# Stacked rows of the new tokens' v and k: block transposes and a DRAM scratch in place of TensorE transposes

## The chip, the core and the metric

The kernel runs on one core of a Trainium2 chip. The metric is the device time of one execution in microseconds; the median of several runs is given. The core's engines run side by side, each with its own queue of instructions: TensorE (matmuls into PSUM banks), VectorE, ScalarE, GpSimd, and SyncE, which only issues transfers. They meet at semaphores. A wait holds everything that stands behind it in its engine's queue.

## The reference, cut to what is computed

One decoder layer for 256 prompt tokens and 64 new tokens (8 samples of 8). The part that matters here is the gated linear attention branch. For each new sample `b` and head `h` the state takes the new tokens in:

```
q, k, v = projections of x                      # 4 heads, q and k 128 wide, v 256 wide
k_d = k * exp(b_last - b)                       # k with its decay to the block's end
S_new[b, h] = decay * S_old[b, h] + k_d[b, :, h].T @ v[b, :, h]      # sum over the 8 tokens
```

All projections are products with weights of 2048 rows. The prompt's own state is a product of the same kind over 256 tokens.

## The kernel before

Activations lie with features on the 128 partitions and the T = 320 tokens (256 prompt, 64 new) along the row. Each weight "step" makes 128 output features from two weight units of 512 KB. A float32 product is made of three products in a rounded format: ScalarE rounds the weights to `w_hi` (line 343), VectorE subtracts to get `w_lo` (line 637), and TensorE runs 48 matmuls (lines 1141 to 1143). Weights come through four buffers in turn: SyncE loads a unit when the `w_lo` of the unit before it in that buffer is done, and both splits run two steps ahead of TensorE. After a step VectorE reads its PSUM bank (`gate_input`, line 807; TensorE may start step s only when step s-2 is read), and ScalarE makes a sigmoid of it (line 403).

The order is written out by hand. Each engine has a loop over the steps, with extra work hung onto step number t. The change lies in the eight steps S_ZB (t = 0 to 7), in which the gates of the attention branch are projected. In them, besides the weight work:

- VectorE makes `v_t` and `v_ts`, v with tokens on the partitions, by 40 block transposes of 32x256 (`v_to_tokens`, line 814), 4, 4, 8, 8, 8 and 8 of them at the end of t = 0 to 5 (`VT_STEPS`). TensorE waits for all 40 (`vt_ready`) before the prompt's state at t = 6 (line 1287).
- For `S_new`, TensorE needs v and k of each sample and head as rows of tokens in a stack of 32: 4 copies of 8 tokens, so that one matmul over 32 rows (line 1299) sums the products of the high and low parts. At t = 1 ScalarE rounds the parts into `v_x` and `k_x` (lines 439, 442), VectorE subtracts the low parts (lines 839, 842), at t = 5 TensorE turns 16 + 8 blocks of 128x128 into PSUM (`stack_rows`, line 1230), and ScalarE copies them to `vx_t` and `kx_t` at t = 5 and 6 (line 407). The next eight steps (S_VA) use them, from the second on.

Of the kernel before, what the change touches and what calls it, by code (L numbers as in the profile page):

```python
# [24 lines left out]
P = 128  # L25
# [14 lines left out]
BLK = 32  # L40
# [60 lines left out]
def build(nc, A, O):  # L101
    ctx = ExitStack()
    with ctx:
# [49 lines left out]

        v_x = at("v_stacked", M0 + 4 * slot, [P, DEC_B, DV // P, HB, 4, DEC_L])
        k_x = at("k_stacked", M0 + slot, [P, DEC_B, HB, 4, DEC_L])
        o_sb = at("o", M0 + 2 * slot, [P, KE, T])
# [100 lines left out]
        vt_ready = sem("vt_ready")  # L257
        x_hi_parts, x_lo_parts = sem("stacked_rounded"), sem("stacked_split")
        xt_done, xt_copied = sem("stacked_transposed"), sem("stacked_copied")
        ps_done, ps_copied = sem("prompt_state_done"), sem("prompt_state_copied")  # L260
# [22 lines left out]
        out_ready, out_stored = sem("out_ready"), sem("out_stored")  # L283
        dve_own, act_own, pool_own = sem("dve_own"), sem("act_own"), sem("pool_own")

        block = ctx.enter_context(nc.Block())
# [36 lines left out]
        def _(act):  # L323
# [93 lines left out]
            for t, s in enumerate(range(S_ZB, S_VA)):  # L417
# [17 lines left out]
                if t == 1:  # L435

                    for n in (0, 2):
                        for i in range(2):
                            act.activation(v_x[:, :, i, :, n, :].bitcast(F32R), new_tokens(v_sb[:, i::2, :]), ACT.Copy)\
                               .then_inc(x_hi_parts, 1)  # L440
                    for n in (0, 1):
                        act.activation(k_x[:, :, :, n, :].bitcast(F32R), new_tokens(k_dec), ACT.Copy)\
                           .then_inc(x_hi_parts, 1)
                    act.wait_ge(kdt_done, 1)
                    copy_banks(kd_t[:].rearrange("p c n -> p (c n)"), (4, 5), P, kdt_copied)
                if t == 5:
                    act.wait_ge(xt_done, 1)
                    copy_banks(vx_t[:].rearrange("p b n -> p (b n)"), (4, 5, 6, 7), P, xt_copied)
                if t == 6:
                    act.wait_ge(xt_done, 2)  # L450
                    copy_banks(kx_t[:].rearrange("p b n -> p (b n)"), (2, 3), P, xt_copied)
                    act.wait_ge(ps_done, 1)
                    copy_banks(st[:].rearrange("p h n -> p (h n)"), (4, 5), P, ps_copied)
                    act.wait_ge(ps_copied, 2)
                    act.dma_start(O["st_prompt"].rearrange("h d v -> d h v"), st[:]).then_inc(st_stored, 16)
# [165 lines left out]
        def _(dve):  # L621
# [180 lines left out]
            def gate_input(s, n):  # L802
# [4 lines left out]
                acc_t.up(dve.tensor_tensor(tmp[:, s % 2, :], bank[s % 2][:, 0:T], r, ALU.mult))  # L807

            def v_to_tokens(n):

                ct, pf = n // 4, n % 4
                dst = v_t[:, ct // 4, :] if ct < SEQ // BLK else v_ts
                rows = slice(BLK * (ct % 4), BLK * (ct % 4) + BLK)
                dve.transpose(dst[rows, :].rearrange("p (i f) -> p i f", f=P)[:, :, BLK * pf:BLK * pf + BLK],
                              v_sb[BLK * pf:BLK * pf + BLK, :, BLK * ct:BLK * ct + BLK]).then_inc(vt_ready, 1)

            for t, s in enumerate(range(S_ZB, S_VA)):
# [16 lines left out]
                if t == 1:  # L834

                    dve.wait_ge(x_hi_parts, 6)
                    for n in (1, 3):
                        for i in range(2):
                            dve.tensor_tensor(v_x[:, :, i, :, n, :].bitcast(F32R), new_tokens(v_sb[:, i::2, :]),
                                              v_x[:, :, i, :, 0, :], ALU.subtract).then_inc(x_lo_parts, 1)  # L840
                    for n in (2, 3):
                        dve.tensor_tensor(k_x[:, :, :, n, :].bitcast(F32R), new_tokens(k_dec), k_x[:, :, :, 0, :],
                                          ALU.subtract).then_inc(x_lo_parts, 1)
                if t == 0:
# [289 lines left out]
        def _(pe):  # L1134
# [91 lines left out]

            def stack_rows(x, banks):

                for c in range(4 * len(banks)):
                    m = pe.transpose(bank[banks[c // 4]][:, P * (c % 4):P * (c % 4) + P], x[:, P * c:P * c + P], ident)  # L1230
                m.then_inc(xt_done, 1)

            def o_prompt(n):
# [10 lines left out]
            for t, s in enumerate(range(S_ZB, S_VA)):  # L1244
# [24 lines left out]
                if t == 1:  # L1269
# [4 lines left out]
                    m.then_inc(kdt_done, 1)  # L1274
                if t == 5:
                    pe.wait_ge(x_lo_parts, 6)
                    pe.wait_ge(kdt_copied, 2)
                    pe.wait_ge(att_copied, 7)
                    stack_rows(v_x[:].rearrange("p b i h n t -> p (b i h n t)"), (4, 5, 6, 7))
                    stack_rows(k_x[:].rearrange("p b h n t -> p (b h n t)"), (2, 3))  # L1280
                if t == 6:

                    pe.wait_ge(xt_copied, 4)
                    pe.wait_ge(vt_ready, 4 * T // BLK)
# [24 lines left out]
            for c, s in enumerate(range(S_VA, S_ZA)):  # L1309
# [4 lines left out]
                if c == 1:  # L1314
                    pe.wait_ge(xt_copied, 6)
                    pe.wait_ge(ps_copied, 2)
# [227 lines left out]
```

## Time and profile before

| | us |
|---|---|
| median of 3 runs | 971.73 (971.57 to 973.02) |
| the profiled execution's own time | 971.83 |
| its span, first to last instruction | 970.1 |
| TensorE busy in it | 963.7 |
| VectorE / ScalarE / GpSimd busy | 552.9 / 401.2 / 106.6 |

The 1.7 us between the profiled execution's time and its span lie around the instructions. Times in the rows are microseconds from the start of the span. TensorE's busy time overlaps itself, since matmuls are pipelined; what a group of matmuls costs is read from the start of its first to the start of what follows.

### The profile page before, as it was taken

The numbers are of one execution on the slowest core, as the hardware profiler recorded it, in microseconds if no ns is written. First come the engines' busy times: TensorE is split into PE (matmuls) and PEld (weight loads), VectorE is DVE, ScalarE is ACT, GpSimd is POOL, SyncE is SP. The second block draws the span as 40 slices with busy tenths as digits, with TensorE's granted clock in tenths as the row PEclk, the third lists the DMA queues.
The fourth block names the chain that finished last, engine by engine and source line by source line (L and its number), as shares of the span: only waits on it lengthen the run. The fifth ranks groups of instructions, "written<-read, shape, count | busy, mean of one in ns | idle before, by whom it ended". The sixth has DMA issues, their size and how long they took to land.

```text
span 970.1 us, 17380 instructions
## 1 busy us (share of the span) xinstructions
PE 963.7 (99%) x6652; PEld 950.8 (98%) x6652; DVE 552.9 (57%) x751; ACT 401.2 (41%) x496; POOL 106.6 (11%) x102
## 2 busy tenths in 40 slices
PE   9999999999999999999999999999999999999998
PEld 7999999999999999999999999999999999999998
DVE  7757658536785687545444454544445444696443
ACT  7445344432252434444434344443433322464331
POOL 0000001011133462000000000000002333200000
PEclk9999999999999999999999999999999999999999
DMA  9535434475754344444444444444447444336541
GB/s 349 192 110 173 151 115 148 149 241 194 240 159 137 110 145 157 152 152 151 148 155 145 146 147 146 151 151 152 151 151 267 148 145 149 129 131 213 172 159 41
DMA packets 52902, 155.77 MB, mean 161 GB/s; under 512 B 6208, under 2 KB 17280, under 8 KB 52864
## 3 DMA queue, kind: packets, MB, share of 16 engines
q1 hardware_dynamic: 39392, 139.70, 43.2%
q10 hardware_dynamic: 13472, 15.53, 4.7%
q8 instruction: 27, 0.44, 0.2%
q14 instruction: 11, 0.09, 0.0%
HBM read 147.61 MB, written 7.60 MB: 160 GB/s over the span
## 4 chain that ended last, share of the span: by engine, by line
PE 98%; DMA 1%; ACT 1%; DVE 0%; SPq 0%; issue 0%; ACTq 0%; DVEq 0%
PE bank L1141 29%; PE bank L1143 29%; PE bank L1142 29%; PE bank L1424 1%; PE bank L1418 1%; PE bank L1421 1%; PE bank L1195 1%; PE bank L1204 1%; PE bank L1198 1%; DMA state_dec<-in_s 1%; DMA x_sb<-in_x_t 0%; PE bank L1167 0%; PE bank L1169 0%; PE bank L1168 0%; PE bank L1364 0%; PE bank L1305 0%
## 5 line engine op out<-in xcount | busy, mean ns | idle before, releaser
L637 DVE TENSOR_TENSOR w_lo<-w_raw,w_hi 128x1024 fp32r<-128x1024 f32 x252 | 315.4, 1257 | 352.2 <-ACT w_hi L343 184.5
L1141 PE MATMUL bank<-x_hi,w_hi 128*128 128x320 f32 x1216 | 378.2, 311 | 0.0
L1143 PE MATMUL bank<-x_hi,w_lo 128*128 128x320 f32 x1216 | 375.9, 309 | 0.0
L1142 PE MATMUL bank<-x_lo,w_hi 128*128 128x320 f32 x1216 | 375.9, 309 | 0.0
L343 ACT ACTIVATE w_hi<-w_raw 128x1024 fp32r<-128x1024 f32 x148 | 155.7, 1058 | 271.2 <-PE bank L1143 251.5
L1141 PEld LDWEIGHTS bank<-x_hi,w_hi 128*128 128x128 f32 x1216 | 228.2, 188 | 2.4 <-issue 1.6
L1142 PEld LDWEIGHTS bank<-x_lo,w_hi 128*128 128x128 f32 x1216 | 228.3, 188 | 0.2
L1143 PEld LDWEIGHTS bank<-x_hi,w_lo 128*128 128x128 f32 x1216 | 228.3, 188 | 0.0
L542 ACT ACTIVATE w_hi<-w_raw 128x1024 fp32r<-128x1024 f32 x96 | 101.7, 1059 | 104.9 <-PE bank L1143 104.9
L1142 PE MATMUL bank<-m_lo,w_hi 128*128 128x320 f32 x448 | 138.5, 309 | 0.0
L1141 PE MATMUL bank<-m_hi,w_hi 128*128 128x320 f32 x448 | 138.5, 309 | 0.0
L1143 PE MATMUL bank<-m_hi,w_lo 128*128 128x320 f32 x448 | 138.5, 309 | 0.0
L1143 PEld LDWEIGHTS bank<-m_hi,w_lo 128*128 128x128 f32 x448 | 84.1, 188 | 0.0
L1142 PEld LDWEIGHTS bank<-m_lo,w_hi 128*128 128x128 f32 x448 | 84.1, 188 | 0.0
L1141 PEld LDWEIGHTS bank<-m_hi,w_hi 128*128 128x128 f32 x448 | 84.1, 188 | 0.0
L1123 POOL TENSOR_TENSOR sig<-mo 128x320 f32<-128x320 f32 x1 | 1.6, 1635 | 362.0 <-DVE mo L982 362.0
L1143 PE MATMUL bank<-ya_hi,w_lo 128*128 128x320 f32 x128 | 39.6, 309 | 0.0
L1142 PE MATMUL bank<-yb_lo,w_hi 128*128 128x320 f32 x128 | 39.6, 309 | 0.0
L1143 PE MATMUL bank<-yb_hi,w_lo 128*128 128x320 f32 x128 | 39.6, 309 | 0.0
L1141 PE MATMUL bank<-ya_hi,w_hi 128*128 128x320 f32 x128 | 39.6, 309 | 0.0
L1141 PE MATMUL bank<-yb_hi,w_hi 128*128 128x320 f32 x128 | 39.6, 309 | 0.0
L1142 PE MATMUL bank<-ya_lo,w_hi 128*128 128x320 f32 x128 | 39.6, 309 | 0.0
(231 smaller groups left out, 935.8 us busy)
## 6 DMA issues: line engine op xcount, KB each, us to landing
w_raw<-in_w_units SPq DMA_DIRECT2D x259, 512.0 KB, 3.3
state_dec<-in_s ACTq DMA_DIRECT2D x8, 512.0 KB, 6.1
out_st_dec<-state_dec ACTq DMA_DIRECT2D x8, 512.0 KB, 4.2
h<-in_x_t ACTq DMA_DIRECT2D x4, 640.0 KB, 6.2
out_y<-pe_out ACTq DMA_DIRECT2D x16, 160.0 KB, 2.5
x_sb<-in_x_t SPq DMA_DIRECT2D x7, 320.0 KB, 8.4
w_raw<-in_w_units ACTq DMA_DIRECT2D x2, 256.0 KB, 4.1
out_st_prompt<-state ACTq DMA_DIRECT2D x1, 512.0 KB, 2.9
```

What stands on the lines that cost most here:

```text
L343: act.activation(whi[:, q], raw[:, q], ACT.Copy).then_inc(hi_ready, 1)
L542: act.activation(whi[:, q], raw[:, q], ACT.Copy).then_inc(hi_ready, 1)
L637: dve.tensor_tensor(wlo[:, q], raw[:, q], whi[:, q].bitcast(F32), ALU.subtract).then_inc(lo_ready, 1)
L1141: pe.matmul(acc, h, hi[:, k0 + k, :], start=first and k == 0, stop=False)
L1142: pe.matmul(acc, h, lo[:, k0 + k, :], start=False, stop=False)
L1143: m = pe.matmul(acc, l, hi[:, k0 + k, :], start=False, stop=last and k == UK - 1)
L1195: pe.matmul(bank[n][:, 0:T], whi[:, c % 4, w, :], xhi[:, k, :], start=k == 0, stop=False)
L1198: pe.matmul(bank[n][:, 0:T], whi[:, c % 4, w, :], xlo[:, k, :], start=False, stop=False)
L1204: m = pe.matmul(bank[n][:, 0:T], wlo[:, c % 4, w, :], xhi[:, k, :], start=False, stop=k == KX - 1)
L1418: pe.matmul(bank[PG_BANKS[n]][:, 0:T], whi[:, c % 4, w[n], :], mhi[:, k, :], start=k == 0, stop=False)
L1421: pe.matmul(bank[PG_BANKS[n]][:, 0:T], whi[:, c % 4, w[n], :], mlo[:, k, :], start=False, stop=False)
L1424: m = pe.matmul(bank[PG_BANKS[n]][:, 0:T], wlo[:, c % 4, w[n], :], mhi[:, k, :], start=False, stop=k == KX - 1)
```

## The change

The stacked rows are made without TensorE. VectorE block-transposes k of the new tokens too (`k_to_tokens`, eight transposes at t = 1), and takes the new tokens' part of v first of the 40, at t = 0 and 1. At t = 2 ScalarE rounds `v_ts` and the new `k_ts` (64 token rows) into `v_parts` and `k_parts`, and VectorE subtracts the low parts. At t = 3 ScalarE issues eight stores of these parts to a scratch in DRAM, each part twice, in the order of the stack; at t = 4 and 5 it waits until all stores have landed and issues eight loads, two heads at each step, 32 rows of DRAM each, to `vx_t` and `kx_t`. TensorE waits for the loads (`rows_loaded`) where it waited for the PSUM copies. The transposes, their waits, the roundings and subtractions on the old layout and the PSUM copies go. TensorE's waits for `kdt_copied` and `att_copied` move from t = 5 to t = 6.

```diff
                 if t == 1:
-                    for n in (0, 2):
-                        for i in range(2):
-                            act.activation(v_x[:, :, i, :, n, :].bitcast(F32R), new_tokens(v_sb[:, i::2, :]), ACT.Copy)\
-                               .then_inc(x_hi_parts, 1)
-                    for n in (0, 1):
-                        act.activation(k_x[:, :, :, n, :].bitcast(F32R), new_tokens(k_dec), ACT.Copy)\
-                           .then_inc(x_hi_parts, 1)
                     act.wait_ge(kdt_done, 1)
                     copy_banks(kd_t[:].rearrange("p c n -> p (c n)"), (4, 5), P, kdt_copied)
-                if t == 5:
-                    act.wait_ge(xt_done, 1)
-                    copy_banks(vx_t[:].rearrange("p b n -> p (b n)"), (4, 5, 6, 7), P, xt_copied)
+                if t == 2:
+                    act.wait_ge(vt_ready, 2 * (P // BLK))
+                    act.activation(v_parts[:, 0, :], v_ts[:], ACT.Copy).then_inc(parts_hi, 1)
+                    act.wait_ge(kts_ready, 2 * (P // BLK))
+                    act.activation(k_parts[:, 0, :], k_ts[:], ACT.Copy).then_inc(parts_hi, 1)
+                if t == 3:
+                    act.wait_ge(parts_lo, 2)
+                    for part in range(2):
+                        for twin in range(2):
+                            act.dma_start(v_rows[:, twin, part], v_parts[:, part, :].bitcast(F32)).then_inc(rows_stored, 16)
+                            act.dma_start(k_rows[:, part, twin], k_parts[:, part, :].bitcast(F32)).then_inc(rows_stored, 16)
+                if t in (4, 5):
+                    act.wait_ge(rows_stored, 16 * 8)
+                    for h in (2 * t - 8, 2 * t - 7):
+                        rows = slice(BLK * h, BLK * h + BLK)
+                        act.dma_start(vx_t[rows, :, :].bitcast(F32), v_rows[:, :, :, :, DV * h:DV * h + DV]
+                                      .rearrange("b m n t v -> (m n t) b v")).then_inc(rows_loaded, 16)
+                        act.dma_start(kx_t[rows, :, :].bitcast(F32), k_rows[:, :, :, :, DK * h:DK * h + DK]
+                                      .rearrange("b m n t v -> (m n t) b v")).then_inc(rows_loaded, 16)
                 if t == 6:
-                    act.wait_ge(xt_done, 2)
-                    copy_banks(kx_t[:].rearrange("p b n -> p (b n)"), (2, 3), P, xt_copied)
                     act.wait_ge(ps_done, 1)
...
+            def k_to_tokens(n):
+                ct, pf = n // 4, n % 4
+                rows, to = slice(BLK * ct, BLK * ct + BLK), slice(BLK * pf, BLK * pf + BLK)
+                dve.transpose(k_ts[rows, :].rearrange("p (h f) -> p h f", f=DK)[:, :, to],
+                              k_dec[to, :, SEQ + BLK * ct:SEQ + BLK * ct + BLK]).then_inc(kts_ready, 1)
...
-                ct, pf = n // 4, n % 4
+                ct, pf = (n // 4 + SEQ // BLK) % (T // BLK), n % 4
...
                 if t == 1:
-                    dve.wait_ge(x_hi_parts, 6)
-                    for n in (1, 3):
-                        for i in range(2):
-                            dve.tensor_tensor(v_x[:, :, i, :, n, :].bitcast(F32R), new_tokens(v_sb[:, i::2, :]),
-                                              v_x[:, :, i, :, 0, :], ALU.subtract).then_inc(x_lo_parts, 1)
-                    for n in (2, 3):
-                        dve.tensor_tensor(k_x[:, :, :, n, :].bitcast(F32R), new_tokens(k_dec), k_x[:, :, :, 0, :],
-                                          ALU.subtract).then_inc(x_lo_parts, 1)
+                    for n in range(2 * (P // BLK)):
+                        k_to_tokens(n)
+                if t == 2:
+                    for n, (parts, x) in enumerate(((v_parts, v_ts), (k_parts, k_ts))):
+                        dve.wait_ge(parts_hi, n + 1)
+                        dve.tensor_tensor(parts[:, 1, :], x[:], parts[:, 0, :].bitcast(F32), ALU.subtract)\
+                           .then_inc(parts_lo, 1)
...
-                if t == 5:
-                    pe.wait_ge(x_lo_parts, 6)
+                if t == 6:
                     pe.wait_ge(kdt_copied, 2)
                     pe.wait_ge(att_copied, 7)
-                    stack_rows(v_x[:].rearrange("p b i h n t -> p (b i h n t)"), (4, 5, 6, 7))
-                    stack_rows(k_x[:].rearrange("p b h n t -> p (b h n t)"), (2, 3))
-                if t == 6:
-                    pe.wait_ge(xt_copied, 4)
                     pe.wait_ge(vt_ready, 4 * T // BLK)
...
                 if c == 1:
-                    pe.wait_ge(xt_copied, 6)
+                    pe.wait_ge(rows_loaded, 16 * 2 * HB)
```

`v_parts`, `k_parts` and `k_ts` take the place of `v_x`, `k_x` and of k in SBUF. `v_rows` and `k_rows` are DRAM tensors of (sample, copy, copy, token, features).

## Rows read from the trace of the kernel before

**Rows 1.** The page, part 4: the chain that ended last, by engine.
```profile
PE 98%; DMA 1%; ACT 1%; DVE 0%; SPq 0%; issue 0%; ACTq 0%; DVEq 0%
```
**Rows 2.** The timeline of TensorE, 171 to 186 us: start, us, instruction, shapes, count.
```profile
172.14 1.91 PE L1230 MATMUL bank<-consts,v_stacked 128*128 128x128 f32 x16
...
174.68 0.39 PE L1141 MATMUL bank<-x_hi,w_hi 128*128 128x320 f32 x1
...
181.80 3.61 PE L1287 MATMUL bank<-v_tokens,kd_tokens 128*128 128x256 f32 x16
185.06 0.49 PE L1141 MATMUL bank<-x_hi,w_hi 128*128 128x320 f32 x1
```
**Rows 3.** The timeline of VectorE, 145 to 179 us; brackets: idle before, and its releaser.
```profile
145.73 0.49 DVE L807 TENSOR_TENSOR tmp<-bank,r_tok 128x320 f32<-128x320 f32 x1
148.60 1.43 DVE L839 TENSOR_TENSOR v_stacked<-v_b,v_stacked 128x256 fp32r<-128x256 f32 x4 [2.38 <-ACT k_stacked L442]
149.94 0.75 DVE L842 TENSOR_TENSOR k_stacked<-k_dec,k_stacked 128x256 fp32r<-128x256 f32 x2
150.73 1.83 DVE L814 STREAM_TRANSPOSE v_tokens<-v_b 32x256 f32<-32x256 f32 x4
152.59 2.36 DVE L637 TENSOR_TENSOR w_lo<-w_raw,w_hi 128x1024 fp32r<-128x1024 f32 x2
154.87 0.48 DVE L807 TENSOR_TENSOR tmp<-bank,r_tok 128x320 f32<-128x320 f32 x1
155.38 3.73 DVE L814 STREAM_TRANSPOSE v_tokens<-v_b 32x256 f32<-32x256 f32 x8
```
**Rows 4.** The timeline of ScalarE in the same stretch.
```profile
151.28 1.06 ACT L343 ACTIVATE w_hi<-w_raw 128x1024 fp32r<-128x1024 f32 x1 [0.80 <-PE bank L1143]
155.39 0.47 ACT L403 ACTIVATE sig<-tmp 128x320 f32<-128x320 f32 x1 [3.04 <-DVE tmp L807]
```
**Rows 5.** Stretches: busy us and instructions of each engine, TensorE's granted clock, DMA share, GB/s.
```profile
150.00:160.00 10.00, 10.00 (x71) 10.00 (x70) 9.56 (x19) 4.03 (x5) 0.88 (x1) 1.00 0.32 105
```
**Rows 6.** The timeline of ScalarE, with its queue (ACTq), 720 to 745 us.
```profile
730.16 2.16 ACTq L554 DMA_DIRECT2D h<-in_x_t  x4
732.42 2.01 ACT L343 ACTIVATE w_hi<-w_raw 128x1024 fp32r<-128x1024 f32 x2 [2.35 <-issue]
```
**Rows 7.** The three state loads from 195.3 us on: issue in ns, time to landing.
```profile
L410 ACTq DMA_DIRECT2D state_dec<-in_s x1: 381/381/381, 195.3 to 195.3; - x1
...
L410 ACTq DMA_DIRECT2D state_dec<-in_s x2: 526/527/528, 195.7 to 196.3; - x2
...
DMA to landing us min/median/max: 6.9/7.4/7.8
```
**Rows 8.** DMA issues: out<-in, queue, count, KB each, median us to landing.
```profile
out_st_prompt<-state ACTq DMA_DIRECT2D x1, 512.0 KB, 2.9
...
w_s_t<-in_w_s_t SPq DMA_DIRECT2D x1, 256.0 KB, 8.3
...
w_s_dec<-in_w_s_dec SPq DMA_DIRECT2D x1, 64.0 KB, 8.5
```
**Rows 9.** A stretch near the start with all DMA engines busy (columns as in rows 5).
```profile
12.50:15.00 2.50, 2.50 (x19) 2.50 (x18) 2.46 (x4) 2.50 (x5) 0.00 (x0) 1.00 1.04 408
```
**Rows 10.** The last stretch of the span (columns as in rows 5).
```profile
968.00:970.10 2.10, 0.00 (x0) 0.00 (x0) 0.00 (x0) 0.00 (x0) 0.00 (x0) 0.58 0.32 111
```
**Rows 11.** The timeline of TensorE at the end.
```profile
965.92 0.31 PE L1143 MATMUL bank<-m_hi,w_lo 128*128 128x320 f32 x1
```
**Rows 12.** The timeline of TensorE's weight loads at the start.
```profile
1.39 0.50 PEld L1174 LDWEIGHTS bank<-att 128*128 128x128 f32 x2 [1.39 <-POOL att L1061]
...
4.11 0.34 PEld L1174 LDWEIGHTS bank<-att 128*128 128x128 f32 x1 [0.30 <-issue]
6.21 0.59 PEld L1195 LDWEIGHTS bank<-x_hi,w_hi 128*128 128x128 f32 x4 [1.75 <-ACT x_hi L359]
```

More of the change, by code:

```diff
@@ L152, in build @@
         q_128 = at("q_128", M0 + 7 * slot + 2 * KB, [P, HB, P])
-        v_x = at("v_stacked", M0 + 4 * slot, [P, DEC_B, DV // P, HB, 4, DEC_L])
-        k_x = at("k_stacked", M0 + slot, [P, DEC_B, HB, 4, DEC_L])
+        v_parts = at("v_parts", M0 + 4 * slot, [DEC, 2, EB], F32R)
+        k_parts = at("k_parts", M0 + slot, [DEC, 2, HB * DK], F32R)
+        k_ts = at("k_tokens_dec", M0 + 3 * slot, [DEC, HB * DK])
         o_sb = at("o", M0 + 2 * slot, [P, KE, T])
@@ L257, in build @@
         vt_ready = sem("vt_ready")
-        x_hi_parts, x_lo_parts = sem("stacked_rounded"), sem("stacked_split")
-        xt_done, xt_copied = sem("stacked_transposed"), sem("stacked_copied")
+        kts_ready = sem("kts_ready")
+        parts_hi, parts_lo = sem("parts_rounded"), sem("parts_split")
+        rows_stored, rows_loaded = sem("rows_stored"), sem("rows_loaded")
         ps_done, ps_copied = sem("prompt_state_done"), sem("prompt_state_copied")
@@ L284, in build @@
         dve_own, act_own, pool_own = sem("dve_own"), sem("act_own"), sem("pool_own")
+        v_rows = nc.dram_tensor("v_rows", (DEC_B, 2, 2, DEC_L, EB), F32, kind="Internal").ap()
+        k_rows = nc.dram_tensor("k_rows", (DEC_B, 2, 2, DEC_L, HB * DK), F32, kind="Internal").ap()
         block = ctx.enter_context(nc.Block())
@@ L1225, in _ @@
                     step(S_V + b, xhi, xlo, i)
[L1227 to L1231, printed above, removed]
             def o_prompt(n):
```

## The prediction

> **What bounds the kernel now.** I read the chain of waits first: TensorE is 98% of it [rows 1], so a change is worth what it does to TensorE's own instructions and to the gaps between them. Then I read TensorE's timeline around the change: the 24 transposes begin at 172.14 and the next weight step's first matmul at 174.68; that step ends at 181.80, where the prompt's state (L1287) follows at once, and step t=7 starts at 185.06 [rows 2]. No gap stands between them. Then VectorE and ScalarE in the same stretch, since the change moves its work there: from 150 to 160 us VectorE is busy 9.56 of 10 us [rows 5]. The reader should see that VectorE has no free room in steps 1 to 5, that ScalarE splits the weights first (w_hi) and VectorE second (w_lo), and that TensorE's L1287 waits for all 40 of VectorE's v transposes.
>
> **What goes.** 24 transposes, 174.68 - 172.14 = 2.54 us of TensorE [rows 2]. Also six ScalarE roundings and six PSUM copies, six VectorE subtractions and a 2.38 us wait of VectorE for the roundings [rows 3]. These lie beside TensorE's steps; what they free is used in the schedule below. So the most that can be won is 2.54 us, if nothing new stops TensorE. TensorE would then end step t=6 at 172.2 + 7.12 = 179.3 (7.12 is 174.68 to 181.80) and reach L1287 2.5 us earlier than before.
>
> **VectorE's schedule.** Its gate at step 1 ends at 146.22 [rows 3], as before. Then eight block transposes of k, 32x128. The trace has only the 32x256 ones, eight in 3.73 us or 0.47 each [rows 3]; a half-size one costs between 0.23 and 0.47, I take 0.34, near the middle because part of a small instruction is fixed: 2.7 us, to 148.9. Both ends change little, because what follows waits for something else. Four v transposes (1.83 us) end at 150.8 instead of 152.56. The w_lo pair of step 2 cannot use all of that: its second half needs the w_hi that starts at 151.28 and takes 1.06 [rows 4], so the pair ends near 153.6 and the gate at 154.1 (155.35 before).
>
> Now step 2's new work. ScalarE's sigmoid (0.47) and then the rounding of v, 1024 columns wide like a w_hi, 1.06 us [rows 4], to 155.6, and k at half that width, to 156.1. VectorE waits 1.5 us for the first and subtracts: 1.1 us for v (a pair of 1024-wide ones in 2.36 [rows 3]) and 0.7 for k, to 157.4. Eight v transposes, 3.73, end at 161.2, where they ended at 159.11: VectorE is now 2.1 us late. A w_lo pair and gate take 2.76 (152.59 to 155.35 [rows 3]): step 3's gate ends at 164.0, its transposes at 167.7.
>
> **ScalarE's queue.** At step 3 it issues eight stores. Four issues in a row held its queue for 2.26 us, 730.16 to the w_hi at 732.42, which stood behind them [rows 6]: 0.53 to 0.56 each, so eight take 4.2 us, 164.0 to 168.2. Behind them in the queue stands the w_hi of step 4. It now runs 168.2 to 169.3, VectorE idles 1.6 us for it, and step 4's gate ends at 169.3 + 2.76 = 172.1, just where TensorE needs it to start step 6 (172.14): 0.1 us lost.
>
> At step 4 ScalarE then waits for the stores. Call the landing of the last one R. Behind that wait stand four load issues (2.1 us), then the w_hi of step 5 (1.06), for which VectorE's w_lo pair and gate wait (2.76), then the last eight v transposes (3.73), for which TensorE's L1287 waits. The sum is R + 9.7. TensorE is there at 179.3, so it idles R - 169.6, and step 7 starts R - 172.1 later than before (the idle less the 2.5 won). If R is before 172.1, VectorE's own transposes of step 4, to 175.9, set the end: 175.9 + 2.76 + 3.73 = 182.4, an idle of 3.1 and a net loss of 0.6 us.
>
> **R.** The stores are 4 x 256 KB and 4 x 128 KB, 1.57 MB in all. Bounds: the last issue at 168.2 plus the 2.9 us of the lone 512 KB state store [rows 8] gives 171.1. Three state loads, together the same 1.57 MB, were issued from 195.3 to 196.3, and the last landed 7.8 us after its issue, 8.8 after the first one's [rows 7]: 164.0 + 8.8 = 172.8 at the rate of transfers over 128 partitions. The other end: half the rate. The sources are rows of 64 partitions, and no large transfer in the trace is of that form; the only one with 64 partitions, w_s_dec, needed 8.5 us for 64 KB where its neighbour w_s_t needed 8.3 for 256 KB in the same queue [rows 8], so its bytes were no cheaper. Full traffic is 408 GB/s [rows 9]; half is 204, or 7.7 us for the stores, plus 1.6 of fixed landing (2.9 less 0.52 MB at 408) and one to two pairs of weight loads that come between (1.05 MB a pair, 2.6 us): R = 164.0 + 7.7 + 1.6 + 2.6 to 5.1 = 175.9 to 178.4. I take the half rate, R = 177.3, because half of the partitions take part and the only row of that form shows no better.
>
> The rows cannot tell how many of the 16 DMA engines a store of this form gets. The Trainium skill, DMA: Bandwidth & Descriptors, section "Why a DMA increments its semaphore by 16 and not by 1", says that the number is the largest up to 16 that divides the slowest dimension of both sides. By that rule the stores, 64 rows into 8 samples, would run on 8 engines and R would be near 177; at 16 engines it would be the 172.8 of the state loads and the loss 0.7 us before the clock. No run here shows it.
>
> **The clock.** Nothing before has such a gap in TensorE's middle. At the end of the kernel the last matmul starts at 965.92 [rows 11] and the granted clock over 968.0 to 970.1 is already 0.58 [rows 10], so it fell from 2.4 to 1.2 GHz some 2 us after the last matmul. An idle of 7.7 us (R = 177.3) will drop it. At the start, weight loads take 0.34 us from the second one on (from 1.39 to 4.45), and at 6.21 four take 0.59 [rows 12]: half speed for 3.1 to 4.8 us, in which half the work is lost, 1.5 to 2.4. I take 2.0.
>
> **Hidden edits.** The weights are late nowhere: a w_raw load starts when the w_lo before it in its buffer is done, two steps ahead of use, and even twice its landing fits into 14 us. GpSimd's gates come later with the sigmoids but nothing in these steps waits for them. The row loads of steps 4 and 5 are waited for only after the second v_a step, four steps of 7 us later; without that cover they would cost their landing, up to 8 us.
>
> **Sum.** Against the profiled execution, 971.83 us (span 970.1 and 1.7 around it; the median is 971.73): -2.5 + 7.7 + 2.0 = +7.2, that is 979.0.
>
> **Rivals.** (1) The stores go at the full rate, R at most 172.8. For it: the three state loads; against it: 64 partitions. Idle 3.1 to 3.3 us, loss 0.6 to 0.8, so 972.5 if the clock holds, 974.5 if it drops by the 2.0. (2) Faster: the last v transposes are done when TensorE comes, and the whole 2.5 is kept: 969.3. For it: the sample tokens' transposes come first now, VectorE loses its 2.38 wait, and R is early; the point is that the 40th transpose must end by 179.3. Against it: even without any wait for ScalarE the work listed, 164.0 + 3.73 + 2.76 + 3.73 + 2.76 + 3.73, ends at 180.7. (3) The stores are slower than half rate, or more weight loads come between: R of 181 and more, 971.8 + 8.9 + 2.4 = 983 and up.
>
> **Chances.** Forecast (R 175.5 to 180.5, 976.7 to 982.6): 0.66. Rival 1 with the clock held 0.11, with the clock dropped 0.09. Rival 2: 0.06. Rival 3: 0.08. This kernel's runs tell about 0.2%, 1.9 us, from no change. So faster 0.06, same 0.11, slower 0.83. The range from 973.4 to 983.5 leaves out rival 1 with the clock held, rival 2 and part of rival 3, about 0.2.
>
> **What the profile will show.** Right: no L1230; eight DMA issues in a block on ScalarE near 164; a ScalarE wait near 172 to 177 that a DMA ends; TensorE idle before L1287 near 179 with v transposes as releaser; a granted clock under 1 in the page's slices there; from then on a constant lag. Wrong: stores landing by 173, the idle under 4 us, the clock at 1.00 throughout, or a second gap at the row loads' wait in the v_a steps.

## The result: 5.2 us slower, and the profile after

| | before | after |
|---|---|---|
| median of 4 runs each | 971.65 us (971.15 to 973.02) | 976.88 us (976.66 to 977.46) |
| profiled execution, its span | 971.83, 970.1 | 976.66, 974.9 |

The ratio is 1.0053, 95% interval 1.0041 to 1.0065: half a per cent, small but clear of the noise. The forecast was 979.0, range 973.4 to 983.5, slower with 0.83.

The page of the changed kernel, part 4, the chain by engine, against [rows 1]:

```profile
PE 95%; DVE 2%; ACTq 1%; ACT 1%; issue 1%; DMA 0%; SPq 0%; DVEq 0%
```

TensorE has lost 3% of the chain to VectorE, ScalarE and ScalarE's queue (ACTq). What TensorE waited for is in its waits (us in total, times, longest):

```profile
PE bank L1158 <- DVE tmp L819: 4.6, 1, 4.6
PE bank L1293 <- DVE v_tokens L833: 1.6, 1, 1.6
```

Neither wait was there before. TensorE's timeline from the last matmul of step t=5 to the first of t=7 answers to [rows 2]; L1158 and L1293 are the old L1141 and L1287:

```profile
171.73 0.31 PE L1160 MATMUL bank<-x_hi,w_lo 128*128 128x320 f32 x1
...
176.65 0.64 PE L1158 MATMUL bank<-x_hi,w_hi 128*128 128x320 f32 x1 [4.61 <-DVE tmp L819]
177.09 0.47 PE L1159 MATMUL bank<-x_lo,w_hi 128*128 128x320 f32 x1
...
184.97 0.31 PE L1160 MATMUL bank<-x_hi,w_lo 128*128 128x320 f32 x1
186.90 3.69 PE L1293 MATMUL bank<-v_tokens,kd_tokens 128*128 128x256 f32 x16 [1.62 <-DVE v_tokens L833]
190.24 0.49 PE L1158 MATMUL bank<-x_hi,w_hi 128*128 128x320 f32 x1
```

Matmuls of a step follow each other by 0.15 us, so step 5 ended at 171.88. From there to step 7 it is 18.36 us; before it was 12.92, from 172.14, the transposes included. The difference of 5.44 is: the transposes gone, -2.54; a gap before step 6, +4.77 (176.65 - 171.88); step 6 longer, 8.47 (to 185.12) in place of 7.12, +1.35; a gap before the prompt's state, +1.78; and 0.08 in that state.

Stretches of the same trace (columns as in [rows 5]) show why step 6 is longer:

```profile
171.90:176.40 4.50, 0.14 (x1) 0.00 (x0) 2.56 (x3) 2.00 (x2) 0.00 (x0) 0.98 0.46 147
176.40:179.60 3.20, 2.95 (x11) 2.95 (x12) 3.01 (x8) 1.33 (x2) 0.87 (x1) 0.50 0.84 213
```

In its first 3 us the granted clock is 0.50, that is 1.2 GHz, after the gap of 4.6 us. The 40 slices of the page don't show it: a slice is 24 us.

Why the first gap is there is read in ScalarE's timeline with its queue, against [rows 6]:

```profile
163.49 0.47 ACT L408 ACTIVATE sig<-tmp 128x320 f32<-128x320 f32 x1 [4.37 <-DVE tmp L819]
163.50 1.16 ACTq L453 DMA_DIRECT2D v_rows<-v_parts  x1
164.70 0.59 ACTq L454 DMA_DIRECT2D k_rows<-k_parts  x1
165.32 2.20 ACTq L453 DMA_DIRECT2D v_rows<-v_parts  x1
...
168.17 1.47 ACTq L453 DMA_DIRECT2D v_rows<-v_parts  x1
...
170.29 1.74 ACTq L453 DMA_DIRECT2D v_rows<-v_parts  x1
172.06 0.59 ACTq L454 DMA_DIRECT2D k_rows<-k_parts  x1
172.75 2.00 ACT L348 ACTIVATE w_hi<-w_raw 128x1024 fp32r<-128x1024 f32 x2 [8.78 <-PE bank L1160]
176.63 0.47 ACT L408 ACTIVATE sig<-tmp 128x320 f32<-128x320 f32 x1 [1.88 <-DVE tmp L819]
176.79 0.34 ACTq L459 DMA_DIRECT2D v_stacked_rows<-v_rows  x1
```

The eight issues take from 163.50 to 172.65, 9.15 us, and not some 0.5 each; a store of v holds the queue 1.2 to 2.2 us. The split of step 4's weights (w_hi, L348) starts when they are through. The bracket there names a TensorE bank as the releaser of its 8.78 us; the queue rows show that the issues kept it. And the first row load goes out at 176.79, 0.16 us after the sigmoid began: the wait for the stores' landing cost next to nothing.

VectorE's timeline, against [rows 3]:

```profile
145.87 2.61 DVE L825 STREAM_TRANSPOSE k_tokens_dec<-k_dec 32x128 f32<-32x128 f32 x8
...
155.22 1.22 DVE L859 TENSOR_TENSOR v_parts<-v_tokens_dec,v_parts 64x1024 fp32r<-64x1024 f32 x1 [1.49 <-ACT v_parts L446]
...
162.97 0.48 DVE L819 TENSOR_TENSOR tmp<-bank,r_tok 128x320 f32<-128x320 f32 x1
163.49 3.72 DVE L833 STREAM_TRANSPOSE v_tokens<-v_b 32x256 f32<-32x256 f32 x8
173.84 2.36 DVE L649 TENSOR_TENSOR w_lo<-w_raw,w_hi 128x1024 fp32r<-128x1024 f32 x2 [6.63 <-ACT w_hi L348]
176.11 0.48 DVE L819 TENSOR_TENSOR tmp<-bank,r_tok 128x320 f32<-128x320 f32 x1
176.51 3.69 DVE L833 STREAM_TRANSPOSE v_tokens<-v_b 32x256 f32<-32x256 f32 x8
180.23 2.36 DVE L649 TENSOR_TENSOR w_lo<-w_raw,w_hi 128x1024 fp32r<-128x1024 f32 x2
182.51 0.48 DVE L819 TENSOR_TENSOR tmp<-bank,r_tok 128x320 f32<-128x320 f32 x1
183.02 3.73 DVE L833 STREAM_TRANSPOSE v_tokens<-v_b 32x256 f32<-32x256 f32 x8
```

Until 167.2 VectorE runs as worked out. Then it idles 6.6 us for w_hi; its gate of step 4 (L819) ends at 176.6, and that is when step 6 may start. From there it works without a pause: the eight transposes of step 4, which stood behind that gate, a pair of `w_lo`, the next gate, and the last eight transposes, which end at 186.75; that is when the prompt's state may start.

While only the stores run, half of the 16 DMA engines are busy, at half the traffic of [rows 9]:

```profile
166.50:168.50 2.00, 2.00 (x15) 2.00 (x14) 0.67 (x2) 0.00 (x0) 0.00 (x0) 1.00 0.50 180
168.50:170.50 2.00, 2.00 (x16) 2.00 (x15) 0.00 (x0) 0.00 (x0) 0.00 (x0) 1.00 0.52 204
```

### The profile page after: what moved, and what is told of

Read it like the earlier page. It is cut to its first block, busy times and chain, and to the rows that moved or that the text cites. A ratio compares the mean times of both kernels' runs of the same rounds, so it can differ in the third digit from the quotient of the medians.

```text
span 974.9 us, 17341 instructions
## 1 busy us (share of the span) xinstructions
PE 962.8 (99%) x6628; PEld 949.5 (97%) x6628; DVE 555.1 (57%) x755; ACT 398.0 (41%) x486; POOL 106.3 (11%) x102
## 4 chain that ended last, share of the span: by engine, by line
PE 95%; DVE 2%; ACTq 1%; ACT 1%; issue 1%; DMA 0%; SPq 0%; DVEq 0%
PE bank L1158 28%; PE bank L1160 28%; PE bank L1159 28%; PE bank L1430 1%; PE bank L1424 1%; PE bank L1427 1%; PE bank L1212 1%; PE bank L1221 1%; PE bank L1215 1%; DVE v_tokens L833 1%; ACTq L453 1%; DVE w_lo L649 1%; PE bank L1184 0%; PE bank L1186 0%; PE bank L1185 0%
## 5 line engine op out<-in xcount | busy, mean ns | idle before, releaser
L1158 PE MATMUL bank<-x_hi,w_hi 128*128 128x320 f32 x1216 | 378.7, 311 | 4.6 <-DVE tmp L819 4.6
L348 ACT ACTIVATE w_hi<-w_raw 128x1024 fp32r<-128x1024 f32 x148 | 155.4, 1057 | 277.0 <-PE bank L1160 254.1
L1158 PEld LDWEIGHTS bank<-x_hi,w_hi 128*128 128x128 f32 x1216 | 228.8, 188 | 7.3 <-DVE tmp L819 4.9
L1158 PE MATMUL bank<-m_hi,w_hi 128*128 128x320 f32 x448 | 138.4, 309 | 0.0
L1158 PEld LDWEIGHTS bank<-m_hi,w_hi 128*128 128x128 f32 x448 | 84.1, 188 | 0.0
L1158 PE MATMUL bank<-ya_hi,w_hi 128*128 128x320 f32 x128 | 39.6, 309 | 0.0
L1158 PE MATMUL bank<-yb_hi,w_hi 128*128 128x320 f32 x128 | 39.6, 309 | 0.0
```

The costliest lines, as they stand in the source:

```text
L348: act.activation(whi[:, q], raw[:, q], ACT.Copy).then_inc(hi_ready, 1)
L1158: pe.matmul(acc, h, hi[:, k0 + k, :], start=first and k == 0, stop=False)
```

## The experiments

Theory A: the hold of ScalarE's queue by the issues is the cause; it comes from stores that use 8 of the 16 engines, and everything else follows from the late w_hi. The rivals differ from run to run. All are compared with the kernel before, run on the same chip. In some profiled executions the first matmuls were slower (four of 128x320 in 1.27 us in place of 0.75, until about 10 us from the start), so their later times stand up to 1.8 us later; distances, not times, are compared.

### No transfers

The stores and loads go, and GpSimd fills the stacked rows.

```diff
-                            act.dma_start(v_rows[:, twin, part], v_parts[:, part, :].bitcast(F32)).then_inc(rows_stored, 16)
-                            act.dma_start(k_rows[:, part, twin], k_parts[:, part, :].bitcast(F32)).then_inc(rows_stored, 16)
...
+                if t == 5:
+                    for x in (vx_t, kx_t):
+                        pool.memset(x[:].bitcast(F32), 0.0).then_inc(rows_loaded, 1)
```

> Leaves out the eight stores and eight loads; GpSimd fills the stacked rows with zeros, so the new samples' states lack their new tokens. Theory A (the transfers do the harm, by holding ScalarE's queue and with it w_hi, the gate and the last v transposes; VectorE's added work alone costs little): without any hold VectorE's list after the gate of step 3 (163.5 in the changed kernel) is 3.7 + 2.8 + 3.7 + 2.8 + 3.7 = 16.7 us, the last v transpose ends near 180.2, TensorE waits some 1.3 us for it, step 7 starts near 183.6 instead of 190.2: about 970.3 us. Theory B (VectorE's and ScalarE's added work is what delays): 975 to 977, as the changed kernel.

971.14 us (970.21 to 972.21), ratio 0.9994 (0.9985 to 1.0004). The gap before step 6 is gone, and of TensorE's new waits one is left:

```profile
PE bank L1282 <- DVE v_tokens L819: 1.2, 1, 1.2
```

Against the kernel before this is -0.6 us where the change is +5.2, so the transfers cost 5.8. The rest of the change is worth 0.6, with an interval from a gain of 1.5 to a loss of 0.4, and not 2.5: without any wait for the transfers VectorE's list ends 1.2 us after TensorE is there. The 1.3 that this would leave of the 2.54 lies within the interval. The prediction had put this at 180.7 - 179.3 = 1.4.

### The form of the stores

The same bytes are stored, each store into 64 rows of DRAM that lie together. In a second kernel the stores read 128 partitions of another tile.

```diff
-                            act.dma_start(v_rows[:, twin, part], v_parts[:, part, :].bitcast(F32)).then_inc(rows_stored, 16)
+                            act.dma_start(v_flat[v_at:v_at + DEC], v_parts[:, part, :].bitcast(F32)).then_inc(rows_stored, 16)
```

> The same eight stores of the same bytes from the same 64 partitions, each to 64 rows in one block of the scratch (destination 64 x row) instead of 8 samples x 8 tokens; loads unchanged, so the stacked rows hold tokens in a wrong order. Theory A (the form 8 x 8 x row puts a store on half of the DMA engines, and the issue is held back by them): each issue 0.4 to 0.6 us, ScalarE's queue held 4.4 us instead of 9.2, DMA share over 0.5 while only stores run, step 6 of TensorE starts within 0.5 us of the end of step 5, the last v transposes end near 182, about 972.0 us (974 if the clock falls and is not covered). Theory C (64 source partitions or the 1.57 MB themselves hold the queue, whatever the form of the destination): issues of 1.2 to 2.2 us for v as before, 976.9 us.

> The stores read 128 partitions of another tile (half as long rows, same bytes) and write 128 rows in one block; the stacked rows then hold wrong data. Theory A (half of the engines in the changed kernel, and beyond that the rate of all engines): issues and hold like those with 64 plain rows, about 7 us, since the same bytes go through the same 16 engines beside the weights. Theory H (64 source partitions still slow the plain rows): issues of 0.4 to 0.6, a hold of 4.4 us, the gap before step 6 under 0.5 us.

Plain rows: 975.39 us (975.14 to 976.73), ratio 1.0038 (1.0023 to 1.0052). 128 partitions: 974.53 us, a single run. The stretch in which only stores run, of the one and of the other:

```profile
169.30:170.30 1.00, 1.00 (x9) 1.00 (x8) 0.00 (x0) 0.00 (x0) 0.00 (x0) 1.00 1.03 395
```

```profile
167.30:169.30 2.00, 2.00 (x15) 2.00 (x15) 0.00 (x0) 0.42 (x1) 0.00 (x0) 1.00 1.04 395
```

The DMA share is 1.03 and 1.04 at 395 GB/s, where the old form had 0.50 and 0.52 at 180 and 204: the old form left half of the engines' time unused. No row counts the engines. The Trainium skill, DMA: Bandwidth & Descriptors, section "Why a DMA increments its semaphore by 16 and not by 1", has the rule (the largest number up to 16 that divides the slowest dimension of both sides, here 8 samples); these traces agree, 0.50 and 0.52 against 1.03. But with plain rows the hold fell only to 6.95 us, where theory A expected 4.4: that part of it missed. With 128 partitions it was 5.15, between the 4.4 of the one theory and the 7 of the other, so that run bears neither out; its gap before step 6 was 0.67. And a gain of 1.5 us over the change, with intervals that overlap, is no more than likely. The first and the last issue, and the w_hi behind them, with plain rows:

```profile
165.31 0.50 ACTq L456 DMA_DIRECT2D v_rows<-v_parts  x1
...
171.64 0.62 ACTq L457 DMA_DIRECT2D k_rows<-k_parts  x1
172.36 2.01 ACT L348 ACTIVATE w_hi<-w_raw 128x1024 fp32r<-128x1024 f32 x2 [6.59 <-issue]
```
At 395 GB/s the bytes take 1.57 MB / 395 GB/s = 4.0 us, and the load of a weight unit (0.52 MB, 1.3 us) falls in the same time.

### The wait and the loads moved on

The wait for the landing and the loads go from steps 4 and 5 to 6 and 7.

```diff
-                if t in (4, 5):
+                if t in (6, 7):
```

> The wait for the stores and the loads move from steps 4 and 5 to steps 6 and 7. Theory A: the wait costs 0.2 us at most in the changed kernel and the load issues lie beside the v transposes of VectorE, so the last v transpose stays near 186.8 and the time at 976.9 (within 0.5). Theory D (what I predicted: the wait for the stores and the four load issues behind it delay w_hi, the gate and the transposes): the second gap of 1.6 us before the prompt's state closes, 975.3 or less.

982.43 us (979.25 to 985.18), ratio 1.0099 (1.007 to 1.0128). The gap before step 6 stays (5.6 us, behind a hold of 10.1), and so does the one before the prompt's state, which theory D wanted closed. From the end of step 4's gate to the end of the last transposes it is 10.16 us (177.80 to 187.96), as in the change (176.59 to 186.75). So neither the wait for the landing nor the four loads behind it were what the transposes waited for: theory D is out. But the 976.9 of theory A missed too. What neither theory had is a new wait, on the old states of the samples that are loaded in the next steps:

```profile
PE bank L1311 <- DMA state_dec<-in_s: 4.7, 2, 3.5
...
PE bank L1293 <- DVE v_tokens L833: 1.2, 1, 1.2
```

The last four row loads now go out from 201.70, right before the state loads at 203.6, in the same queue. The profiled execution is the slowest of the four.

### TensorE kept busy in the gap

28 matmuls whose results nobody reads stand before step 6, so that the clock holds.

```diff
+                if t == 5:
...
+                    for n in range(28):
+                        pe.matmul(bank[6][:, 0:T], xhi[:, n % KX, 0:P], xhi[:, n % KX, :], start=True, stop=True)
```

> 28 extra matmuls of 128x320 into a free bank (4.1 us) run on TensorE after step 5, in the gap of 4.6 us, so that TensorE does not idle there. Theory A (the last v transpose alone sets the start of the prompt's state, 186.8): step 6 runs at the full clock and ends 1.6 us earlier, the gap before the prompt's state grows by the same, time 976.9 (within 0.5). Theory E (the fallen clock is part of the price, as in my sum): 975.3 or less.

977.78 us (977.3 to 981.04), ratio 1.0061 (1.0044 to 1.0078): no gain. In the profiled execution, the one of 981.04, step 6 runs at 2.4 GHz, and the gap before the prompt's state grows to 2.92 us, by about as much as step 6 is shorter. Then the state itself runs at half clock, 6.68 us in place of 3.69:

```profile
188.41 6.68 PE L1298 MATMUL bank<-v_tokens,kd_tokens 128*128 128x256 f32 x16 [2.92 <-DVE v_tokens L833]
```

The other three executions show no such stretch: their mean granted clock is 0.999 to 1.000, against 0.997 in this one. They took 977.3 to 978.24, and still nothing is won. So in the changed kernel the slow clock of step 6 cost nothing: VectorE's last transposes set the time at which step 7 starts, and step 6 only filled the wait for them.

### The prompt's state one step later

TensorE's products of the prompt's state and ScalarE's copies of it go from t = 6 to 7.

```diff
-                if t == 6:
+                if t == 7:
                     pe.wait_ge(kdt_copied, 2)
                     pe.wait_ge(att_copied, 7)
                     pe.wait_ge(vt_ready, 4 * T // BLK)
```

> The prompt's state on TensorE and its PSUM copies on ScalarE move from step 6 to step 7; nothing else differs from the changed kernel. Theory A: the gap before step 6 (4.6 us, waiting for the gate behind w_hi) and the fallen clock in step 6 (1.6) stay; the second gap (1.6) goes: step 7 starts at about 185.3 instead of 190.2 and the prompt's state, 3.3 us, comes after it: 975.2 in all. Theory G (the last v transposes alone set the price, the rest is covered by them): nearly the whole loss goes, 971 or less.

976.06 us (974.79 to 977.88), ratio 1.0039 (1.0024 to 1.0055). The second wait is gone, the first (4.6) left. By the medians that gives back 1.0 us (5.2 against 4.2 over the kernel before); with an interval of 1.5 us to either side this takes in the 1.6 that the wait had cost, and is not clear of nothing.

### The transfers from GpSimd's queue

The same eight stores are issued by GpSimd at step 3, and all eight loads at step 5; ScalarE's queue is free, but for a wait at step 7 in which it finds the loads landed.

```diff
                 gate(t, zb_gate[:, t, :])
+                if t == 3:
+                    pool.wait_ge(parts_lo, 2)
...
+                            pool.dma_start(v_rows[:, twin, part], v_parts[:, part, :].bitcast(F32)).then_inc(rows_stored, 16)
+                            pool.dma_start(k_rows[:, part, twin], k_parts[:, part, :].bitcast(F32)).then_inc(rows_stored, 16)
+                if t == 5:
+                    pool.wait_ge(rows_stored, 16 * 8)
+                    for h in range(HB):
...
```

> All sixteen transfers are issued by GpSimd (stores after its gate of step 3, the wait and the loads after its gate of step 5); forms and bytes as in the change. Theory A (what costs is that w_hi stands behind the stores in ScalarE's queue): ScalarE's w_hi of step 4 starts with step 3's sigmoid, VectorE runs on as without transfers, TensorE's gap before step 6 closes, one gap of about 1.2 us stays before the prompt's state: 970.5 to 971.5. Theory F (the traffic itself, late weights or row loads that come late beside the state loads, costs as much): 975 or more.

970.73 us (970.2 to 971.38), ratio 0.9989 (0.9979 to 0.9998): under the kernel before. The queue of GpSimd is not held:

```profile
165.16 0.75 POOL L1095 DMA_DIRECT2D v_rows<-v_parts  x1
165.91 0.59 POOL L1096 DMA_DIRECT2D k_rows<-k_parts  x1
166.49 0.56 POOL L1095 DMA_DIRECT2D v_rows<-v_parts  x1
...
180.23 0.62 POOL L1101 DMA_DIRECT2D v_stacked_rows<-v_rows  x1 [2.07 <-DMA k_rows<-k_parts]
```

The stores are issued in 4.6 us, and they land later than in the changed kernel: the loads wait for them until 180.23, not 176.79. The access patterns are the same, but the stores did not run the same on the DMA engines. These are busy 0.9 of the time and not 0.5, at no more traffic; why, no run shows:

```profile
168.00:170.00 2.00, 2.00 (x16) 2.00 (x15) 2.00 (x3) 0.00 (x0) 1.81 (x4) 1.00 0.89 201
170.00:172.00 2.00, 2.00 (x15) 2.00 (x15) 1.91 (x5) 1.42 (x2) 0.87 (x1) 1.00 0.92 189
```

A later split of weights waits 2.3 us for its weights there, which TensorE does not feel: in these steps it waits 1.2 us only, for the v transposes, as without any transfers. So with the same bytes, a later landing and fuller DMA engines, 6.3 us are won (from +5.2 to -1.1). This is the strongest evidence for theory A's first half: what cost was the queue in which the issues stood. The Trainium skill, DMA: Bandwidth & Descriptors, section "Issuing engines are not separate DMA queues", says that issuing from several engines saves only the time to initiate the transfers, usually small beside the transfers themselves. Here that time was 9.15 us of a queue on which the critical path runs, beside at most 13.3 us from the first issue (163.50) to the landing of all stores (by 176.79), and moving it was worth 6.3 us. "Usually small" did not hold here.

### All repairs on ScalarE's queue

The tokens of the samples are ordered by time and not by sample, so that stores go into rows that lie together; the stores of the hi parts go to step 2 and those of the lo parts to step 3, the state to t = 7. In a first kernel the loads stand in step 6, in a second in steps 4 and 5 as in the change.

```diff
-                if t == 3:
-                    act.wait_ge(parts_lo, 2)
-                    for part in range(2):
+                if t in (2, 3):
+                    act.wait_ge(parts_lo if t == 3 else parts_hi, 2)
...
+                            act.dma_start(v_rows[twin, t - 2], v_parts[:, t - 2, :].bitcast(F32)).then_inc(rows_stored, 16)
```

> New tokens kept in the order time x sample (stationary operand and mask of their attention too), so that a store writes 64 rows in one block and a load reads 32 rows of equal distance; the high parts are stored at step 2 and the low parts at step 3, the loads go to step 6, the prompt's state to step 7. Theory A: ScalarE's queue is held by half as many stores at a time and has idle time before w_hi is due, no gap is left on TensorE in steps 6 and 7, the 2.5 us of the transposes are won: 969.0 to 969.5, below both kernels. If the holds of 3.5 us still reach the gate of step 4: 970 to 972.

> The kernel with token order by time, hi stores at step 2, lo stores at step 3 and the state at t=7, but the row loads back in steps 4 and 5. Theory A (that kernel lost 5.8 us only because its row loads of step 6 delayed the sample states' loads): the stall on state_dec is under 1 us, no other takes its place, and the time is 5 us under its 977.8: 971.5 to 973. Rival (two halves of the stores cost ScalarE's queue as much as one block, and step 4's wait for the landing then delays w_hi again): a gap before step 6 or 7 of over 2 us, and 974 or more.

Loads in step 6: 977.77 us (976.47 to 979.83), ratio 1.0067 (1.0053 to 1.0081). Loads in steps 4 and 5: 969.67 us (969.11 to 970.67), ratio 0.998 (0.997 to 0.9989). The first has no gap at steps 6 and 7, but this wait; the second has neither:

```profile
PE bank L1321 <- DMA state_dec<-in_s: 5.8, 2, 3.6
```

The row loads keep the engines full at little traffic. Two stretches, first of the kernel with late loads, then, almost without row loads (the last went out at 180.87), of the one with early ones:

```profile
188.00:195.00 7.00, 7.00 (x50) 6.72 (x49) 2.76 (x3) 2.30 (x3) 0.00 (x0) 1.00 1.11 201
```

```profile
188.00:195.00 7.00, 7.00 (x51) 6.74 (x50) 1.73 (x3) 2.62 (x5) 0.87 (x1) 1.00 0.98 357
```

With late loads the DMA engines are full for 201 GB/s up to the moment when the state loads are issued (196.7), and these land up to 12.7 us after their issue, against 8.6 with early loads. The 5.8 us of waits, and about 2 us that 4 us at a granted clock of 0.50 cost after them, account for 7.8 of the 8.1 between the two. The miss of the loads in steps 6 and 7 reads the same way: there the states landed up to 13.6 us after issue.

The lo stores of the second kernel, and the w_hi behind them:

```profile
165.20 0.45 ACTq L454 DMA_DIRECT2D v_rows<-v_parts  x1
...
167.11 1.25 ACTq L455 DMA_DIRECT2D k_rows<-k_parts  x1
168.46 2.01 ACT L348 ACTIVATE w_hi<-w_raw 128x1024 fp32r<-128x1024 f32 x2 [2.80 <-issue]
```

Held for 3.2 us in place of 9.15, w_hi comes in time for step 6. This kernel beats both of the case: 2.0 us under the kernel before, 7.3 less than the change by the medians.

### GpSimd's queue and the later state

GpSimd's queue as above, and the state at t = 7.

> All stores and loads from GpSimd's queue, as in the earlier run of that queue, and the prompt's state formed one weight step later (t=7). Theory A (with the transfers off ScalarE's queue only the 1.2 us wait for the last v transposes was left of the change's cost): that wait goes, and the time is 1.2 us under that run's 970.7: 969.2 to 969.9, ratio 0.9975 to 0.999. Rival: the wait only hid another one (the state's copies by ScalarE, now one step closer to the sample states' loads), and the time stays at 970.3 to 971.

970.97 us, but from 968.97 to 977.15, ratio 0.9999 (0.9984 to 1.0015). The wait for the transposes is gone, and in the profiled execution one on the states has come, as the rival said (TensorE's waits, then the issue of the states in ScalarE's queue):

```profile
PE bank L1312 <- DMA state_dec<-in_s: 2.7, 2, 2.3
```

```profile
193.57 3.17 ACTq L415 DMA_DIRECT2D state_dec<-in_s  x1
```

GpSimd's loads go out late, from 180.46, since the stores land late. How much the states suffer differs from run to run.

### One repair at a time

Only the order of the tokens, and only the split of the stores over steps 2 and 3 (in the old form):

> Only the order of the samples' tokens is changed, by time and not by sample, so that each store goes into 64 rows that lie together in DRAM; all else as in the changed kernel. Theory A (the form of the stores is worth what the kernel with plain rows showed, whose data was not the reference's): the issues hold ScalarE some 7 us and not 9.2, the gap before step 6 is 2 to 3 us, the clock stays at 2.4 GHz, and the time is 975 to 976, 1 to 2 under the changed kernel. Rival (the plain rows gained by something else, the loads' other data for one): 976.5 to 978.

> Only the order of the stores is changed: the four of the hi parts are issued in step 2, as soon as ScalarE has rounded, the four of the lo parts in step 3. Theory A (the hold of ScalarE's queue, at 9.2 us for eight, sets the cost, and half of it at a time fits beside VectorE's work): the first four hold 155.6 to 160.2, the gate of step 3 comes 1 us later, 163.9, the second four hold to some 169, w_hi and the gate of step 4 follow at 172.3, a gap of 0.5 us before step 6 in place of 4.6, some 3 us before the prompt's state, no stretch of half clock in step 6: 972.5 to 974.5. Rival (what counts is the landing of the last store, and that comes no earlier by the split): step 4's wait holds w_hi, and the time is 975.5 or more.

By time: 976.88 us (976.56 to 977.07), ratio 1.0053 (1.0036 to 1.007), no more and no less than the change: the expectation missed. The hold is 7.2 us as expected, 2 less. But VectorE's transposes over the new order are dearer, four in 2.83 us against 1.84, and the gate of step 3 comes 1.3 us later by that and the ones of k:

```profile
150.42 2.83 DVE L844 STREAM_TRANSPOSE v_tokens_dec<-v_b 32x256 f32<-32x256 f32 x4
```

The gap before step 6 is still 3.8 us, the clock drops, and nothing is won.

Split: 974.63 us (973.73 to 975.37), ratio 1.0028 (1.0018 to 1.0038). The gap before step 6 is 0.3 us and the one before the state 2.9, as expected; what comes on top is that the state's 16 matmuls then take 5.27 us in place of 3.69, with the granted clock at 0.50 in the first 3 us of them:

```profile
183.20 5.27 PE L1293 MATMUL bank<-v_tokens,kd_tokens 128*128 128x256 f32 x16 [2.93 <-DVE v_tokens L833]
```

Alone the three repairs give 1.0 (state), 0.0 (order) and 2.3 us (split), together, with early loads, 7.3: each alone uncovers the next wait of the chain. By itself only the split is clear of the noise. No run left one repair out of the three, so what the order of the tokens adds to the 7.3 is not shown.

## Why the prediction was right

**What goes** was right: the 2.54 us of transposes are gone from TensorE.

**VectorE's schedule** was right to about 1 us at each point: k's transposes 2.61 us (2.7 predicted), subtractions done at 157.0 (157.4), gate of step 3 at 163.5 (164.0).

**ScalarE's queue** is the step that was mis-sized. "0.53 to 0.56 each, so eight take 4.2 us" came from four loads [rows 6]; it measured 9.15. That the half rate of the stores is part of it is shown by the stores at full rate, which held the queue 6.95 and 5.15 us; what holds an issue back, and why these were not at 4.2, is not. So step 4's gate ended at 176.6, not 172.1, and "0.1 us lost" before step 6 was 4.6.

**R** was near in value, and its reason, the half rate, is borne out by the share of 0.50. The traffic of the stores thins out after 175.5, and the loads that wait for the last landing go out at 176.79; predicted were 177.3. But ScalarE hardly waited for it: the queue was held until 172.65, and after w_hi, w_lo and the gate of step 4 the stores had landed. R and the issue are two faces of one thing, the same bytes on their way; the prediction put the time into the wait, the chip put it into the issue.

**The path to the state** was another than R + 9.7. That path ran: loads from 176.79, the w_hi of step 5 from 178.74. But it came to VectorE some 0.4 us before VectorE was free, and by the prediction's own sum it ends at 176.8 + 9.7 = 186.5 at the latest. What ended at 186.75 is the path that the prediction had for an early R only, VectorE's own list behind the gate of step 4: transposes, w_lo pair, gate, transposes, 10.16 us from 176.59. The prediction had that gate at 172.1. The run with later loads shows the same 10.16 us with the loads out of the way. That the 40th transpose came when predicted (187.0) is therefore luck: the term that was too small, the issues, moved the one path to where the other had been expected.

**The clock** was counted where it did not count. It fell as said, and some 3 us at half speed cost step 6 1.35 us. But step 6 lay before the wait for the transposes, whose time VectorE alone sets, so the slow clock only shortened that wait. Predicted were 7.7 of idle time and 2.0 of clock; measured, 4.77 + 1.78 of gaps and 1.35 of clock, together 7.9. With the 2.0 left out the sum is -2.5 + 7.7 = +5.2, and +5.2 was measured. The runs with the busy TensorE, three of which kept their clock and won nothing, show that the clock term was wrong; that the rest agrees to the tenth is the same luck as above.

**Hidden edits.** The weights were on time in the changed kernel, and the row loads hidden, both as said; with GpSimd's queue a split waited for weights, 2.3 us and 2.5 us, without TensorE waiting for it. What was not seen is that the row loads can only be moved on at the price of the samples' states.

**The rivals.** Full rate (rival 1) would not have given 972.5: stores at 395 GB/s gave 975.4 and 974.5. The second of these is also what rival 1 gave for a dropped clock, and in it the state did run in part at half clock (5.38 us), but it is a single run; the first is above both. Rival 2's threshold, 1.4 us missed even without transfers, was measured at 1.2. Of the signs that were named, the constant lag, the eight issues, the v transposes as releaser and the missing L1230 came; the ScalarE wait that a DMA ends did not, and the clock was visible in a stretch of 3 us alone, not in the page's slices. One of the signs of being wrong came as well: the idle before the prompt's state was 1.8 us, under 4, and at 185, not 179. The larger gap, 4.77, stood before step 6, where 0.1 had been forecast. The time came out in the range all the same, since the two gaps and the clock add up to what one gap was to be.

**Still open** is why stores from 64 partitions at 395 GB/s hold the queue 6.95 us and those from 128 partitions 5.15, where the bytes need 4.0. The weight unit loaded meanwhile could explain 1.3 of it; no run took that load away. Nor did any run issue the stores from SyncE's queue.

## What to carry to other kernels

A transfer issued from an engine's queue costs that engine its issue, and the issue is no constant: the bytes that the DMA engines still have to take give only a floor for it (here 4.0 us at the full rate, where 5.15, 6.95 and 9.15 were held). Look at what stands behind it in the queue. Before moving work off a busy TensorE, follow the queue of every engine that takes it over to the next thing that TensorE waits for: here it was the split of the weights two steps ahead. And a repair that alone gives little need not be worthless: of three waits in a chain, taking one away shows only the next.

## What the runs showed of the hardware

- The same store of k held ScalarE's queue for 0.59 us in the change and once for 3.02 in the kernel with split stores, where the DMA share was 0.94 in the stretch from 165 to 167 in which it was issued (165.93); from GpSimd all stores took 0.56 to 0.75.
- Loads into 32 partitions, in rows of 1 KB and 512 bytes, kept the DMA share at 1.1 for 201 GB/s; a stretch almost without them moved 357 at 0.98.
- The clock fell to 1.2 GHz after gaps of 3.8 and 4.6 us before step 6, and in profiled executions of three kernels after one of 2.9 before the state (in one of these kernels three other executions show no fall); in the kernel with plain rows it stayed up after gaps of 2.4 and 2.9. So gaps of the same length went both ways.
- Block transposes of 32x128 took 0.30 to 0.33 us, those of 32x256 0.46 with rows that lie together and 0.71 over strided ones.
